# Gate and up products of four feed-forward layers with 512 moving columns, the two halves of a split activation side by side

## The diff under test

In the gate and up units one weight load now serves 512 moving columns, `h_hi` and `h_lo` side by side, and a second one serves `wlo`·`h_hi` with 256 columns. The two sums land in the two halves of a whole bank. Two banks each for gate and up take the place of one each; the two extra are those that also hold the conditioning rows and the sums of squares, so the conditioning columns are taken out at other points and the up product of the first group waits until the variance has been read. VectorE copies the one sum out of PSUM and adds the other before it goes on. The down units are as before. In three mixers units of the stream change place or are prepared at another point, and one more part of the output product of the second mixer is begun beside its attention. The core of the diff:

```diff
--- before.py
+++ after.py
-              b_q2 b_q2 ada ada b_out0 b_out1 b_out0 - b_out1 - b_out0 b_out1""".split()
-OUT_PARTS = ((6, 7, 0), (1, 2), (3,))
+              b_q2 b_q2 ada ada b_out0 - b_out1 - b_out0 - b_out1 - b_out0 b_out1 b_out0 b_out1""".split()
+OUT_PARTS = ((6, 7, 0), (1, 2), (3,), (4,))
...
-    ("ada_a", 4, "ada", None), ("mk1", 1, "fm", "ctx"), ("ada_a", 4, "ada", None), ("mv1", 1, "tm", "ctx"), ("a_out", 4, "fm", "mix"), ("ffn0", 3 * NI, "ffn", "lat"),
+    ("ada_a", 6, "ada", None), ("mk1", 1, "fm", "ctx"), ("ada_a", 2, "ada", None), ("mv1", 1, "tm", "ctx"), ("a_out", 4, "fm", "mix"), ("ffn0", 3 * NI, "ffn", "lat"),
...
-    ("e_nk1", 1, "fm2", "both"), ("ada_h5", 6, "ada", None),
-    ("e_nq", 1, "fm", "lat"), ("ada_h6", 1, "ada", None), ("e_nq", 1, "fm", "lat"), ("e_nv", 2, "tm2", "both"),
+    ("e_nk1", 1, "fm2", "both"), ("ada_h5", 7, "ada", None),
+    ("e_nq", 2, "fm", "lat"), ("e_nv", 2, "tm2", "both"),
...
+GROUPS = [(4 * n, 4) for n in range(10)] + [(40, 3), (43, 3), (46, 2)]
...
-        h_hi = sb("h_hi", [P, KB, 512], FR)
-        h_lo = sb("h_lo", [P, KB, 512], FR)
+        h_both = sb("h_both", [P, 2, KB, 512], FR)
+        h_hi, h_lo = h_both[:, 0], h_both[:, 1]
...
-        def psum(name):
-            return ctx.enter_context(nc.psum_tensor(name, [P, 512], FP))
-
-        L = [psum("L0"), psum("L1")]
+        def psum(name, banks=1):
+            return ctx.enter_context(nc.psum_tensor(name, [P, 512 * banks], FP))
+
+        GB, UB = psum("GB", 2), psum("UB", 2)
+        L = [GB[:, 0:512], GB[:, 512:1024]]
+        M0, N0 = UB[:, 0:512], UB[:, 512:1024]
         Dn = [psum(f"D{i}") for i in range(4)]
-        M0 = psum("M0")
-        N0 = psum("N0")
...
-                g_bank, u_bank = L[b0 % 2], L[(b0 + 1) % 2]
+                (g_hi, g_lo), (u_hi, u_lo) = [[b[:].rearrange("p (a c n) -> p a c n", a=2, c=2)[:, :, c, :] for c in range(2)]
+                                              for b in (GB, UB)]
...
                 def convolve(i, g_job):
                     dve.wait_ge(job_done, g_job + 1)
-                    if scaled:
-                        conv(f_y, pair(g_bank[:]), [tap(i, n) for n in range(3)], tap(i, 3), offsets) \
-                            .then_inc(job_evac, 1)
-                    else:
-                        step(V.tensor_tensor(f_g, pair(g_bank[:]), over_rows(rs[:]), ALU.mult))
+                    step(V.tensor_copy(f_g, g_lo))
+                    sync()
+                    step(V.tensor_tensor(f_g, g_hi, f_g, ALU.add))
+                    sync()
+                    if not scaled:
+                        step(V.tensor_tensor(f_g, f_g, over_rows(rs[:]), ALU.mult))
                         sync()
-                        conv(f_y, f_g, [tap(i, n) for n in range(3)], tap(i, 3), offsets).then_inc(job_evac, 1)
+                    conv(f_y, f_g, [tap(i, n) for n in range(3)], tap(i, 3), offsets).then_inc(job_evac, 1)
 
                 def multiply(i, u_job):
                     dve.wait_ge(job_done, u_job + 1)
+                    step(V.tensor_copy(f_h, u_lo))
+                    sync()
+                    step(V.tensor_tensor(f_h, u_hi, f_h, ALU.add))
+                    sync()
                     dve.wait_ge(R["ffn_act"], i + (f * NI + 1))
-                    V.tensor_tensor(f_h, f_s, pair(u_bank[:]), ALU.mult).then_inc(job_evac, 1)
+                    V.tensor_tensor(f_h, f_s, f_h, ALU.mult).then_inc(job_evac, 1)
...
+                def wide(r, which, k, part, start, stop):
+
+                    s = (w0 + r) % RING
+                    hi, lo = [q[s][:].rearrange("p (k n) -> p k n", n=256)[:, k, part * P:part * P + P] for q in (whi, wlo)]
+                    b = (GB, UB)[which][:, 512 * part:512 * part + 512]
+                    mm(b, hi, h_both[:, :, k, 0:T], start=start, stop=False, skip_group_check=True)
+                    return mm(b[:, 0:T], lo, h_hi[:, k, 0:T], start=False, stop=stop, skip_group_check=True)
+
                 def chunk(r, i, which):
 
-                    s = (u0 + r) % RING
-                    pe.wait_ge(raw_used[s], i + ((u0 + r) // RING + 1))
+                    pe.wait_ge(raw_used[(u0 + r) % RING], i + ((u0 + r) // RING + 1))
                     pe.wait_ge(job_evac, i * 2 + (b0 + which - 1))
-                    b = L[(b0 + which) % 2]
-                    w = [q[(w0 + r) % RING][:].rearrange("p (k n) -> p k n", n=256) for q in (whi, wlo)]
                     for part in range(2):
                         for k in range(KB):
-                            ins = mm3(b[:, part * T:part * T + T], [q[:, k, part * P:part * P + P] for q in w],
-                                      [q[:, k, 0:T] for q in (h_hi, h_lo)], k == 0, k == KB - 1)
+                            ins = wide(r, which, k, part, k == 0, k == KB - 1)
+                    ins.then_inc(job_done, 1)
+
+                def opening(n):
+
+                    pe.wait_ge(*used(jl[n].unit))
+                    if n == 0:
+                        pe.wait_ge(job_evac, b0)
+                        for k in range(KB):
+                            pe.wait_ge(R["h_lo_done"], h_in[0] + k + 1)
+                            for part in range(2):
+                                ins = wide(n, 0, k, part, k == 0, k == KB - 1)
+                            if mid and k == 5:
+                                mid()
+                    else:
+                        if n == 1:
+                            pe.wait_ge(R["rv_done"], stats[0])
+                            pe.wait_ge(R["mod_ready"], (1, 2, 5, 7)[f])
+                        else:
+                            pe.wait_ge(job_evac, b0 + n - 1)
+                        for part in range(2):
+                            for k in range(KB):
+                                ins = wide(n, n % 2, k, part, k == 0, k == KB - 1)
                     ins.then_inc(job_done, 1)
 
                 def down(r, i, first=False):
...
-                job(jl[0], True, h_in[0], mid=mid)
+                for n in range(4):
+                    opening(n)
                 h_in[0] += KB
-                for j in jl[1:4]:
-                    job(j)
                 down(1, 1, first=True)
...
-            job(JOBS["b_out0"][0], True, None, b_mixed, order=(4,), begin=False, end=False)
-            job(JOBS["b_out1"][0], True, None, b_mixed, order=(4,), begin=False, end=False)
...
+                if h == 2:
                     upto(JOBS["mk1"][0].unit)
...
+                if i == passes + 1:
+                    upto(JOBS["e_nq"][1].unit)
...
```

More of the change, by code:

```diff
@@ L487, in rows_out @@
                 name, j = MODS[copied[0]]
-                if copied[0] % 4 == 3:
+                whole = [g for g, (u0, m) in enumerate(GROUPS) if u0 + m == copied[0] + 1]
+                if whole:
                     act.wait_ge(*used(j.unit))
-                    if copied[0] > 3:
-                        act.wait_ge(R["ada_turned"], copied[0] // 4)
+                    if whole[0]:
+                        act.wait_ge(R["ada_turned"], whole[0])
                     A.activation(ada_row[:], m_rows, ACT.Copy).then_inc(R["ada_out"], 1)
@@ L566, in attention @@
                         if kind == "ada":
+                            upto(JOBS[j][0].unit + 1)
                             rows_out()
-                            upto(JOBS[j][0].unit + 1)
                         elif kind == "part":
@@ L797, in _ @@
                 s = e % 2
+                if e == 2 * HGH + 1:
+                    upto(JOBS["e_nq"][1].unit)
                 if e < 2 * HGH:
@@ L866, in _ @@
                 square(x, i)
-            for _ in range(3):
+            for _ in range(2):
                 rows_out()
             root()
-            act.wait_ge(R["mod_ready"], 3)
+            act.wait_ge(R["mod_ready"], 4)
             apply(lambda k: mod[:, 1, k, 0:1])
-            jobs("o_b")
+            for n, j in enumerate(JOBS["o_b"]):
+                upto(ahead(j.unit))
+                if n == 1:
+                    rows_out()
             def o_round(n):
@@ L1106, in ffn @@
                 n0 = steps[0]
-                per = 5 if scaled else 6
+                per = 9 if scaled else 10
                 with dve.Fori(2, NI - 1) as i:
@@ L1290, in _ @@
                     weigh(h + 1)
-                else:
+                variance(h)
+                if h == 2:
                     upto(JOBS["mk1"][0].unit)
-                variance(h)
                 if h == 1:
@@ L1309, in modulation @@
             def modulation(layer, c0, c1, ready, gains, fin=None):
-                dve.wait_ge(R["ada_turned"], 6 * layer + c1 // 8)
+                dve.wait_ge(R["ada_turned"], sum(u0 + m <= 24 * layer + c1 // 2 for u0, m in GROUPS))
                 bias = vc("ada_b", 48 * layer + c0, c1 - c0).unsqueeze(2).to_broadcast([P, c1 - c0, 2])
@@ L1387, in _ @@
             upto(JOBS["b_out"][2].unit)
+            modulation(0, 16, 32, 2, [])
```

(40 more changed lines are left out.)

## The program it belongs to

```python
def conv_ffn(h, w_up, conv_w, conv_b, w_down):
    u, g = jnp.split(h @ w_up, 2, axis=-1)
    g = causal_dwconv(g, conv_w, conv_b)      # three taps along the tokens, per hidden unit
    return (jax.nn.silu(g) * u) @ w_down
```

## Baseline

| | |
|---|---|
| median of 3 runs | 1579.45 us (1573.24 to 1580.46) |
| profiled execution | 1581.93 us, span 1580.1 us |
| TensorE busy | 1494.9 us, 95% of the span |
| VectorE busy | 1007.6 us, 64% |
| ScalarE busy | 672.5 us, 43% |
| granted TensorE clock, mean | 0.974 |
| chain that ended last | PE 84%, DVE 7%, ACT 4%, DMA 3% |

### Profiler output for the unedited kernel

The page is one execution under the profiler, slowest core; times in us unless marked ns, Lnnn a source line. Parts: engine busy times, 40 slices in busy tenths (PEclk is TensorE's granted clock), DMA queues, the critical chain, the costliest instruction groups (busy, mean ns, idle before and its releaser), DMA issues.

```text
span 1580.1 us, 28697 instructions
## 1 busy us (share of the span) xinstructions
PE 1494.9 (95%) x11886; PEld 1393.5 (88%) x11886; DVE 1007.6 (64%) x1454; ACT 672.5 (43%) x767; POOL 6.8 (0%) x19
## 2 busy tenths in 40 slices
PE   6989699999999899999999997989999999899997
PEld 6987499999987699999788876789999989899997
DVE  5684667666755666666766664647666667676665
ACT  5443434334544454334554542444344443444342
POOL 0000000000000000000000000000000000000000
PEclk9999799999999899999999998999999999999999
DMA  5432544554456335554525666135545455445541
GB/s 226 161 134 103 217 167 166 200 186 159 160 220 240 134 134 187 191 185 182 207 81 186 218 223 240 54 107 213 186 163 206 163 217 185 185 164 206 181 166 54
DMA packets 38815, 274.84 MB, mean 174 GB/s; under 512 B 4432, under 2 KB 5584, under 8 KB 5840
## 3 DMA queue, kind: packets, MB, share of 16 engines
q1 hardware_dynamic: 37296, 264.26, 45.8%
q0 software_dynamic: 720, 6.82, 1.1%
q10 hardware_dynamic: 720, 2.61, 0.4%
HBM read 272.62 MB, written 1.05 MB: 173 GB/s over the span
## 4 chain that ended last, share of the span: by engine, by line
PE 84%; DVE 7%; ACT 4%; DMA 3%; issue 2%; SPq 0%; DVEq 0%; ACTq 0%
PE L L1634 57%; PE D L1634 15%; DMA raw<-in_units 2%; PE M L1713 2%; PE N L1721 2%; DVE wlo L909 2%; ACT whi L483 2%; DVE arena L986 1%; PE D L2015 1%; PE N L2028 1%; PE D L1789 1%; PE D L1756 1%; DMA t<-in_mem 0%; PE D L1924 0%; DVE arena L982 0%
## 5 line engine op out<-in xcount | busy, mean ns | idle before, releaser
L1634 PE MATMUL L<-h_hi,whi 128*128 128x256 f32 (+1 forms) x2096 | 615.9, 294 | 38.5 <-DVE wlo L909 23.6
L1634 PE MATMUL L<-h_lo,whi 128*128 128x256 f32 (+1 forms) x2096 | 609.8, 291 | 0.0
L1634 PE MATMUL L<-h_hi,wlo 128*128 128x256 f32 (+1 forms) x2096 | 609.8, 291 | 0.0
L1634 PEld LDWEIGHTS L<-h_hi,whi 128*128 128x128 f32 x2096 | 408.5, 195 | 54.6 <-issue 40.3
L1634 PEld LDWEIGHTS L<-h_lo,whi 128*128 128x128 f32 x2096 | 408.5, 195 | 3.9 <-issue 0.2
L1634 PEld LDWEIGHTS L<-h_hi,wlo 128*128 128x128 f32 x2096 | 408.2, 195 | 4.0
L909 DVE TENSOR_TENSOR wlo<-raw,whi 128x2048 fp32r<-128x2048 f32 x107 | 244.8, 2289 | 118.5 <-ACT whi L483 118.1
L1064 DVE TENSOR_TENSOR wlo<-raw,whi 128x2048 fp32r<-128x2048 f32 x96 | 219.8, 2289 | 112.0 <-ACT whi L607 112.0
L483 ACT ACTIVATE whi<-raw 128x2048 fp32r<-128x2048 f32 x107 | 203.2, 1907 | 149.0 <-PE L L1634 104.5
L607 ACT ACTIVATE whi<-raw 128x2048 fp32r<-128x2048 f32 x96 | 181.0, 1902 | 0.2
L1634 PE MATMUL D<-hd_hi,whi 128*128 128x256 f32 x640 | 181.1, 283 | 0.0
(11 more groups left out here) (285 smaller groups left out, 1821.3 us busy)
## 6 DMA issues: line engine op xcount, KB each, us to landing
raw<-in_units SPq DMA_DIRECT2D x251, 1024.0 KB, 4.9
arena<-in_band POOLq DMA_DIRECT2D x1, 2304.0 KB, 11.2
arena<-in_nax POOLq DMA_DIRECT2D x1, 1536.0 KB, 6.6
t<-in_mem ACTq DMA_DIRECT2D x1, 1024.0 KB, 7.9
x<-in_x ACTq DMA_DIRECT2D x1, 1024.0 KB, 12.4
t<-in_ctx POOLq DMA_DIRECT2D x1, 1024.0 KB, 5.4
arena<-in_ctx POOLq DMA_DIRECT2D x1, 1024.0 KB, 7.1
out<-t SPq DMA_DIRECT2D x8, 128.0 KB, 2.0
```

The source lines that it names most:

```text
L1634: ins = mm(dst, w[a], h[b], start=start and n == 0, stop=stop and n == 2, skip_group_check=True)
```

## A guess before measuring

At first sight matmul spacing on TensorE bounds the loops, but VectorE's longer round was to take over in the first two layers. About +28 us for the feed-forward layers and -13 us for the mixers gave 1594 us, range 1566 to 1610.

## Timing with the edit

Change in run time: +0.87%.

The changed kernel takes 1592.26 us (median of 13 runs, 1584.15 to 1596.57), the kernel before 1579.45 us (1569.25 to 1586.74): ratio 1.0087, interval 1.0064 to 1.011. It is slower by about 13 us.

The account below looks back on a forecast made before the run.

Parts of the forecast that it names:

- Time and direction: Whole kernel: 1594 us; chances faster 0.2, within 0.5% 0.22, slower 0.58.
- Loop: the step that failed: Feed-forward loops: VectorE's round becomes about 17.95 us, then about 17.0; +5.4 us for each first two layers, -2.4 each last two.
- Start and end of the layers: Ahead of and behind the loops: VectorE's added operations delay first groups about 3 to 5 us, last product up to 3, per layer.
- Matmul saving: Gate and up units: a wide matmul saves 0.013 us against two narrow; 19 us in all, a group would need 16.85.
- Mixers: Mixers: new order removes most of one 7.5 us wait for a weight unit, other moves some 5 us; -13 us.
- The prediction's own way to the other side: VectorE's added operations fit its idle time; matmul saving and mixers bring about 1550 us; chance of faster 0.2.

## Looking back

### Why the total was right, and where the prediction erred

**The main cause.** The kernel became 13 us slower (1592.3 against 1579.5 us) because VectorE's added copy and addition lengthen a chain of dependent steps ahead of and behind the loop of each feed-forward layer, where nothing covers it. A layer has 11 groups of a gate, an up and a down unit, and a loop holds groups 2 to 9. With the second sum, its copy and its addition left out in groups 0, 1 and 10 alone and kept in the loop, the kernel took 1559.8 us, 32 us less than the changed one; with them left out everywhere it took 1557.5 us.

**Time and direction: right, the closeness by luck.** The forecast was 1594 us, made of +28 us for the four layers and -13 us for the mixers. The traces give +29 and -14 us, by the shift of TensorE's work at the ends of each layer. But the +29 us came about in another way than forecast: the loops were to lose 6 us and gained 7, and the first and last groups were to lose the other 22 us and lost 36. Two errors of 13 and 14 us cancelled.

**Loop: the step that failed.** The prediction said that in the loop an operation of 512 elements with the wait for its result takes 0.96 us, so that VectorE's own round would be about 17.95 us in the first two layers and TensorE would have to follow it: +5.4 us for each of them. Measured, a copy and the addition that depends on it start 0.72 us apart, and the longer step, 0.96 us, remained where it was before, ahead of the first tap of the convolution. The four operations add 2.97 us to a round, not 3.9 (335.21 to 336.65 and 345.11 to 346.64 in the loop of the first layer). The idle time that can take them up had been put at 3.2 us, and that was right: 17.28 - 3.2 + 2.97 is 17.05, and VectorE's round came to 17.04 us, just below the 17.07 us that TensorE needs. So the loop became faster, not slower: 1.7 us in each layer. The error was to take the distance measured at one pair of operations for all pairs. It isn't even that of the pair everywhere: in group 1, outside the loop, the multiplication by the row scale and the first tap start 0.72 us apart (251.33 to 252.05). In the loop the column of taps is addressed by the loop's register; whether that makes the 0.24 us, no run here tests.

```profile
251.33 0.69 DVE L1088 TENSOR_TENSOR arena<-arena,rs 128x512 f32<-128x512 f32 x1
252.05 0.74 DVE L989 TENSOR_SCALAR arena<-arena,vec 128x256 f32<-128x256 f32 x2
```

**Start and end of the layers: right in kind, too small.** The prediction gave 3 to 5 us to the first groups of a layer and up to 3 us to its last product. Measured are 4.2 to 5.5 us in the first groups, and 1.3 to 5.5 us at the end, 36 us in all. There VectorE convolves a gate, ScalarE applies the activation and rounds the next unit, VectorE forms that unit's remainder and only then multiplies: the steps follow each other without slack, and four more operations of about 0.72 us in each group go straight into the waits. TensorE waited 9.1 us in four places for the remainder of the third gate unit, 9.8 us for the last hidden rows, and 3.1 us for a bank. That makes 22 of the 24 us for which TensorE stood still there. The other 12 of the 36 us are longer busy time (228.9 against 216.7 us, with fewer matmuls), and they came with the clock, which the prediction did not have: after a standstill of 2.6 us the granted clock lay at 0.54 for the next 3.6 us, and while the last down product of the first layer ran, at 0.50 for 5.7 us.

The Trainium skill, TensorE: Matmul & The Clock Gate, section "What's actually happening", says that the clock is gated down by default and released by activity. The trace agrees in kind: the fall followed a standstill, and with the copies left out outside the loop TensorE ran through the same stretch without a gap at 1.00.

**Matmul saving: right in sign, half the size.** The prediction took 0.013 us for each wide matmul (512 columns in place of two narrow ones of 256) from a run of wide ones, 0.227 us apart. In the loops a wide one followed by a narrow one takes 0.353 us, not 0.347, so the saving is 0.007 us, and a group needs 17.07 us where 16.85 had been forecast. The alternation alone isn't what takes the 6 ns, as the up product of group 2 of the first layer ran at 0.347 us a pair; what does stays open. Where nothing else was in the way it was worth 12 us over the whole kernel (1569.4 us with narrow and 1557.5 us with wide matmuls, both without copies); the forecast had been 19 us.

**Mixers: right in size, in part for another reason.** With the mixers' new stream order and the new banks alone, and narrow matmuls into one sum in the layers as before, the kernel took 1569.4 us, 10 us less than before. The wait for a unit of weights, 8.1 us in total before, is 2.0 us after. But of the 14 us that the stretches outside the layers gain in the changed kernel only 7 are less standstill. The other 7 are shorter busy time (718.1 against 725.2 us) for as many matmuls: the granted clock rose there, for instance from 0.97 to 1.00 between the third and the fourth layer. The prediction had no such term. Over the whole program the two effects on the clock hide each other: the mean is 0.974 in both traces.

**The rivals.** That the wide matmuls or their shared banks hold the layers up is refuted: with the wide matmuls split into narrow ones, and VectorE's work unchanged, the kernel took 1596.0 us, and with the banks kept and only the second sum, its copies and additions gone it took 1557.5 us. The prediction's own way to the other side, that VectorE's operations fit into its idle time and the kernel comes down to about 1550 us, came true for the loop alone. Why both operations are needed in place of one, no run here shows. The Trainium skill, PSUM — Partial Sum Buffer, section "Specifications (TRN2)", says that an instruction of VectorE may take at most one tensor from PSUM; by that rule two sums that both lie there need a copy first.

The division of the 36 us into 24 us of standstill and 12 us of longer work is read from the traces; no run changed the one without the other.

### What to carry to other kernels

In a software pipeline the loop and its first and last groups have different bounds: cost an added operation in each of them, since the loop may have idle time for it (here four operations a round, 32 rounds in all, moved the median by 2 us, within the spread of the runs, though in the first two layers VectorE's round then lay only 0.03 us below TensorE's) while the dependent chain at the start and end passes it on in full, once per layer. A saving on the busiest engine is worth what is left after the work that it moves to another one; here 12 us of matmul time were bought with 32 us. Take the time from one operation to the next from the same kind of pair in the same place, and count a standstill of TensorE at more than its length: here 24 us of it cost 36. Two errors can cancel in a total, so check a forecast stretch by stretch.

### What the runs showed that had not been expected

- The clock: a standstill of 2.6 us was followed by 3.6 us at a granted clock of 0.54, and one of 3.2 us by 5.7 us at 0.50. The second in the profile, in the busy time by stretch around the last down product of the first layer (stretch, us, busy time and instructions of PE, PEld, DVE, ACT and POOL, granted clock, DMA share, GB/s):

```profile
414.50:417.90 3.40, 0.25 (x3) 0.05 (x2) 3.40 (x4) 2.43 (x2) 0.00 (x0) 0.84 0.69 282
417.90:423.60 5.70, 5.67 (x26) 5.70 (x27) 3.64 (x4) 1.28 (x3) 0.00 (x0) 0.50 0.89 312
```

- A matmul of 512 columns followed by one of 256 took 0.353 us in the loops, although runs of either kind alone give 0.227 + 0.120 = 0.347 us and the same pairs took 0.347 us in some stretches outside them and at their start.
- Half of what the new stream order gained was work at a higher granted clock and not less waiting (busy time outside the layers 718.1 against 725.2 us).
- VectorE's distance between two dependent operations of 512 elements was 0.72 us ahead of an addition or the multiplication by the row scale, and 0.96 us ahead of the multiplication by a column of taps, in the same loop; outside the loop the latter was 0.72 us too.
